# Encoder layer on eight cores: x loaded as channels by tokens with its norm applied behind the products, attention and memory roots as steps of their own, attention steps spaced wider

## The chip, the cores and the metric

The kernel runs on one Trainium2 chip, as one program on all 8 cores. The cores don't exchange anything; each computes the output of its own 64 tokens of 512 and recomputes what it needs of the others. The metric is the device time in microseconds of the slowest core; lower is better. Engines are called PE (TensorE), DVE (VectorE), ACT (ScalarE), POOL (GpSimd) and SP (SyncE, which here only issues DMAs).

## What is computed

One encoder layer, cut to what matters here:

```python
h = rmsnorm(x, norm_mix_g)                       # x: 512 tokens x 1024 channels
aq, ak, av, dq, dk, dv, dz, db, da, mq, gates = split(h @ w_in)
y_attn = windowed_gqa(rmsnorm(aq), rmsnorm(ak), av, sink, rel_table)
qkv = silu(dwconv5(concat(dq, dk, dv), dn_conv_w))        # then l2norm of q and k
y_dn = rmsnorm(gated_delta(forward) + gated_delta(backward), out_g) * silu(dz)
y_mem = cross_attention(rmsnorm(mq), rmsnorm(mem) @ mem_w_kv)
x = x + (sum of sigmoid(gate_b) * (y_b @ w_br_b)) @ w_out
x = x + W_down(silu(a) * b),  [a|b] = dwconv3(rmsnorm(x) @ ffn_w_up)
# rmsnorm(x, g) = x * rsqrt(mean(x * x, over channels) + eps) * g
```

## The kernel before

Every core holds 548 token columns (`XW`): its own 64 tokens with borders, and seven pieces of 68 of the other cores. The order of the work is one list of steps, written by `walk_order()`. Each engine walks this same list and does its own part of each step, in that order; semaphores join the parts. So where a step stands in the list decides what is queued behind it on every engine. `pieces(key)` are the parts of one product with a block of weights; `PARTS` says in how many parts a product is cut. Behind the opening, `walk_order()` lays two sequences into each other: the lane (`decs`, `dec`, `levw`, `levy`, `uw`, `mn`, `chain`: the chunked delta rule, a chain of small 64x64 products with DVE steps between them) and `fill` (pieces of the large products with the small steps of attention and memory), by weights in `WEIGHTS`.

The opening, before the change. SP (line 743) issues in this order: the first tile of x, the gain `g_mix` spread to all partitions, the first 329 KB of the constants (with the identity), the other four tiles of x, the parameters, five units of weights, the rest of the constants. PE waits once for the constants with the identity before it walks the list:

```python
            pe.wait_ge(ident_in, 16)        # L1161
            for st in order:
```

A tile of x is 128 tokens by 1024 channels. Step `xn` squares it and sums on ACT (L1528), takes the root (ACT L1424, DVE L1734) and scales it on DVE (L1816). Step `x` turns it on PE (`transposes`, L841) into channels by tokens; ACT writes the high part `hT_hi` (L1538), DVE the low part `hT_lo` (L1756). Products with full precision are made of three products of such parts: high by high, low by high, high by low weights (L951). The weights of these products are split in the same way: ACT writes `w_hi` (L1401), DVE `w_lo` (L1695). POOL makes `ho` and `he` (the own tokens in one float, L2144, L2147) and `hkey_hi`, `hkey_lo` (L2159).

Then come eight products `("dn", 0)` to `("dn", 7)` of 48 matmuls of 274 columns each, two PSUM banks per product out of four (`G_N`), so product c+2 needs the banks of product c. `product_out` empties them: ACT writes the middle tap of the convolution into `dnc` (L1457), DVE adds four taps per bank straight from PSUM (L1768) and frees the banks with the last one, ACT applies silu (`silu_of`). Behind them stand the small product `bap` (L914), emptied by ACT into `baT`, and `zq`, whose matmuls (L881, L885) use `ho` and `he`. `akv` (L957) follows, then the lane begins.

In the attention part, step `anorm` sums the squares of queries and of three groups of keys on DVE and takes their root on ACT at the same step, so ACT waits there for DVE; `mqnorm` and `("mknorm", 1)` likewise. Attention steps (`attn_s`, `attn_m`, `attn_e`, `attn_d`, `attn_p`, `attn_o`) follow one another with one half unit of the gate products between two of them.

Weights are streamed as 512 KB units through a ring of `RAW_N` = 5 places and four areas added as memory comes free (`AREAS_FREE`): behind `mkv`, behind `attn_o` 1 and `mout`, behind the last `chain`, behind `uw` 0. SP issues the load of a unit when the one before it in its place has been used, strictly in order.

Of the kernel before, what the change touches and what calls it, by code (L numbers as in the profile page):

```python
# [16 lines left out]
CORES = 8  # L17
D, SEQ, P = 1024, 512, 128
KT = D // P
# [27 lines left out]
XW = 548  # L47
BANK_W = XW // 2
CONV_W = BANK_W - 2 * HALO
XT = 5  # L50
# [10 lines left out]
X_COL = [0] + [OWN_W + P * t for t in range(XT - 1)]  # L61
X_N = [OWN_W] + [P] * (XT - 2) + [XW - OWN_W - P * (XT - 2)]
# [149 lines left out]
D_FILLS = {"x": 2, "mx": 2, "baT": 1, "gates_b": 1, "nat": 1, "kT": 5, "dqT": 1, "qss": 1, "x2ss": 1, "bias_a": 1, "aT": 3, "attn_s": 4, "attn_p": 3, "attn_o": 1,  # L212
# [27 lines left out]
PARTS = {"mkv": 6} | {kind: 2 for kind in OWN_KINDS}  # L240
# [52 lines left out]
def walk_order():  # L293

    order = [("xn", 0), ("xn", 1), ("x", 0), ("xn", 2), ("x", 1), ("xn", 3), ("x", 2), ("xn", 4), ("x", 3), ("x", 4), ("hown",), ("hkey",)]
    for c in range(8):
        order += pieces("dn", c)
        order += {0: [("bias_a",)], 2: [("mxn", 0)], 3: [("mxn", 1)], 4: [("mx", 0)], 5: [("mx", 1)]}.get(c, [])
# [8 lines left out]
    fill = sum(([a, b] for a, b in zip(big, small)), []) + big[len(small):] + [("anorm",)]  # L307
    first = halves("mkv", 0)
    fill += first[0:2] + [("anorm2",)] + first[2:4] + [("mqnorm",)] + first[4:6] + [("mqnorm2",)] + first[6:]
    fill += others[0:1] + [("mknorm", 0)] + others[1:2] + [("mknorm", 1)] + others[2:4] + [("mknorm", 2)] + others[4:5] + [("qss",)] + others[5:7] + [("qn",)] + others[7:]  # L310
# [5 lines left out]
    fill += sum(([a, b] for a, b in zip(others, attention)), []) + others[len(attention):] + [("zT",), ("edge_p",)]  # L316
# [114 lines left out]
FIRST_SPLITS = [ORDER.index(st) for st in (("x", 3), ("x", 4), ("hkey",))]  # L431
# [8 lines left out]
def encoder_layer(nc, W, out, stop=None):  # L440
# [7 lines left out]
    with ctx:  # L448
# [59 lines left out]
        xt = place("xt", [P, XT, D], x0)  # L508
# [3 lines left out]
        dnc0 = at_end[0]  # L512
        dnc = after("dnc", [P, 3, XW])
# [17 lines left out]
        g_mix = place("g_mix", [P, D], dnc0)  # L531
        scr = after("scr", [P, D])
# [27 lines left out]
        hkey_lo = after("hkey_lo", [P, KT, 2, P], R)  # L560
        bias = place("bias", [T, AH, KEYS], bias0)
# [11 lines left out]
        tg = after("tg", [P, 2, 2, RES_W])  # L573
        here = at_end[0]
# [39 lines left out]
        def param(name, i=0, n=1, rows=slice(0, P)):  # L614
# [10 lines left out]
        x_in = [signal(f"x_in{t}") for t in range(XT)]  # L625
        ident_in, gmix_in, params_in, consts_in, mem_in, gmem_in, ba_in, table_in, bias_out, bias_in, xo_in, gffn_in, stored = (signal(n) for n in (
            "ident_in", "gmix_in", "params_in", "consts_in", "mem_in", "gmem_in", "ba_in", "table_in", "bias_out", "bias_in", "xo_in", "gffn_in", "stored"))
        table_ready, ss_made, var_made, sqrt_made, x_scaled, m_scaled, part_hi, hown_made = (signal(n) for n in (
            "table_ready", "ss_made", "var_made", "sqrt_made", "x_scaled", "m_scaled", "part_hi", "hown_made"))
# [114 lines left out]
        def _(sync):  # L744
# [4 lines left out]
            for t in range(1, XT):  # L749
                sync.dma_start(xt[:, t, :], W["xs"][t]).then_inc(x_in[t], 16)  # L750
# [1571 lines left out]
```

## Time and profile before

| | |
|---|---|
| time, median of 3 runs | 468.15 us (467.83 to 468.22) |
| the profiled execution | 467.94 us; its slowest core, number 4, spans 466.2 us |
| spans of the eight cores | 452.1 to 466.2 us |
| PE busy | 410.3 us (88%) |
| DVE, ACT, POOL busy | 224.6, 143.4, 71.4 us |
| DMA | 85.07 MB, mean 182 GB/s |

The page cuts the span into 40 slices of 11.65 us; these are its digits for PE and DMA (busy tenths):

```
PE   1579999978798699999999889888798799999996
DMA  8983212363144122239241127943699999999921
```

PE is hardly busy in the first two slices, has small gaps in slices 9 to 14 and 21 to 31, and is full at the end. The DMA engines are full in the opening and from slice 28 to slice 37. A busy PE isn't PE at its peak: a matmul of 274 columns takes about 0.13 us of PE at the 2.4 GHz level of its clock and 0.23 us at 1.2 GHz.

### The profile page before, as it was taken

The page shows a single profiled execution, that of the slowest core. Times are in us where ns is not written, and L with a number is a line of the kernel's source. Part 1 is how long each engine was busy: PE and PEld are TensorE (multiplying, and loading weights), DVE is VectorE, ACT ScalarE, POOL GpSimd, SP SyncE. Part 2 cuts the span into 40 slices and gives each one's busy share as a digit, 9 for nine tenths or more (in the row PEclk, how much of TensorE's full clock was granted, in tenths as well). Part 3 has the DMA queues.
Part 4 walks back from the last instruction along what each step waited for, and adds up shares of the span by engine and source line. Part 5 has one row for each costly group of instructions (what it writes and reads, how often), then busy time and mean ns, then how long its engine had stood idle before and what let it go on. Part 6 is the DMA issues. An engine that isn't in the chain of part 4 may idle for free.

```text
span 466.2 us, 14734 instructions; the slowest of 8 cores (452.1 to 466.2 us)
## 1 busy us (share of the span) xinstructions
PE 410.3 (88%) x6582; PEld 267.5 (57%) x6582; DVE 224.6 (48%) x491; ACT 143.4 (31%) x314; POOL 71.4 (15%) x76
## 2 busy tenths in 40 slices
PE   1579999978798699999999889888798799999996
PEld 1479999438544477776556555547455554444531
DVE  1766896317614587853595652355413110333430
ACT  3734782336442343131232130100003122433420
POOL 0250000022510060143541144000000000000000
PEclk9999999998989799999999999999899989999999
DMA  8983212363144122239241127943699999999921
GB/s 181 328 297 103 92 54 82 128 210 116 47 158 160 48 91 92 93 92 278 102 136 49 53 88 245 373 155 94 219 315 316 355 313 332 331 342 315 380 110 24
DMA packets 23705, 85.07 MB, mean 182 GB/s; under 512 B 2627, under 2 KB 3419, under 8 KB 23515
## 3 DMA queue, kind: packets, MB, share of 16 engines
q1 hardware_dynamic: 23643, 84.14, 54.9%
q8 instruction: 52, 0.85, 0.8%
q14 instruction: 10, 0.08, 0.1%
HBM read 83.85 MB, written 0.27 MB: 180 GB/s over the span
## 4 chain that ended last, share of the span: by engine, by line
PE 73%; DVE 11%; issue 6%; DMA 5%; ACT 4%; SPq 0%; DVEq 0%; ACTq 0%
PE g_bank L881 15%; PE g_bank L951 11%; PE g_bank L885 8%; PE g_bank L961 5%; PE d_bank L1033 4%; PE d_bank L1047 4%; PE g_bank L864 4%; PE g_bank L871 3%; PE d_bank L841 3%; DMA raw<-in_stream 2%; DMA xt<-in_xs 2%; PE g_bank L873 2%; PE d_bank L849 1%; PE d_bank L1110 1%; DVE sc L1946 1%
## 5 line engine op out<-in xcount | busy, mean ns | idle before, releaser
L1047 PEld LDWEIGHTS d_bank<-wx,yx 64*64 64x64 f32 x768 | 25.5, 138 | 23.8 <-issue 22.3
L1047 PE MATMUL d_bank<-wx,yx 64*64 64x64 f32 x768 | 28.9, 225 | 9.3 <-DVE wx L2007 6.7
L1768 DVE SCALAR_TENSOR_TENSOR dnc<-g_bank,par,dnc 128x270 f32<-128x270 f32 x64 | 29.0, 494 | 14.6 <-ACT dnc L1457 13.7
L1695 DVE TENSOR_TENSOR w_lo<-raw,w_hi 128x1024 fp32r<-128x1024 f32 x18 | 23.1, 1288 | 25.8 <-ACT w_hi L1401 25.8
L881 PE MATMUL g_bank<-raw,ho 128*32 128x512 f32 x232 | 32.1, 612 | 2.1 <-DVE dnc L1768 1.1
L1033 PEld LDWEIGHTS d_bank<-yx,nn 64*64 64x64 f32 x800 | 25.4, 134 | 11.7 <-issue 9.6
L2019 DVE TENSOR_TENSOR yx<-yx,d_bank 128x512 f32<-128x512 f32 x24 | 16.5, 686 | 30.2 <-PE d_bank L1051 25.0
L1033 PE MATMUL d_bank<-yx,nn 64*64 64x64 f32 x800 | 28.7, 221 | 0.4 <-DVE yx L2019 0.2
L951 PE MATMUL g_bank<-hT_hi,w_hi 128*128 128x274 f32 x128 | 27.8, 300 | 1.3 <-DVE hT_lo L1756 1.3
L2007 DVE TENSOR_TENSOR wx<-d_bank,cst 128x512 f32<-128x512 f32 x25 | 17.2, 687 | 24.1 <-PE d_bank L1033 24.1
L2094 DVE SCALAR_TENSOR_TENSOR u_c<-d_bank,par,u_c 128x64 f32<-128x64 f32 x44 | 9.5, 277 | 39.7 <-ACT u_c L1669 39.7
L951 PE MATMUL g_bank<-hT_lo,w_hi 128*128 128x274 f32 x128 | 27.6, 297 | 0.0
L951 PE MATMUL g_bank<-hT_hi,w_lo 128*128 128x274 f32 x128 | 27.2, 295 | 0.0
L1051 PE MATMUL d_bank<-yx,wx 64*64 64x64 f32 x640 | 24.5, 226 | 1.5 <-issue 1.5
L1401 ACT CAST w_hi<-raw 128x1024 fp32r<-128x1024 f32 x18 | 18.7, 1046 | 21.9 <-DMA raw<-in_stream 11.5
L841 PE MATMUL d_bank<-cst,xt 128*128 128x128 f32 x40 | 9.8, 426 | 16.7 <-DVE xt L1816 16.7
L951 PEld LDWEIGHTS g_bank<-hT_hi,w_hi 128*128 128x128 f32 x128 | 20.9, 196 | 2.3 <-DVE hT_lo L1756 1.7
L1051 PEld LDWEIGHTS d_bank<-yx,wx 64*64 64x64 f32 x640 | 21.3, 139 | 0.1
L951 PEld LDWEIGHTS g_bank<-hT_lo,w_hi 128*128 128x128 f32 x128 | 21.1, 197 | 0.0
L951 PEld LDWEIGHTS g_bank<-hT_hi,w_lo 128*128 128x128 f32 x128 | 21.0, 195 | 0.0
L885 PE MATMUL g_bank<-raw,he 128*32 128x256 f32 x232 | 18.7, 387 | 0.0
L1669 ACT ACTIVATE u_c<-d_bank,par 128x64 f32<-128x64 f32 x44 | 14.2, 402 | 14.2 <-PE d_bank L852 14.2
(428 smaller groups left out, 838.2 us busy)
## 6 DMA issues: line engine op xcount, KB each, us to landing
raw<-in_stream SPq DMA_DIRECT2D x67, 512.0 KB, 4.5
raw_more<-in_stream SPq DMA_DIRECT2D x29, 512.0 KB, 8.7
raw_late<-in_stream SPq DMA_DIRECT2D x21, 512.0 KB, 10.0
raw_hi<-in_stream SPq DMA_DIRECT2D x18, 512.0 KB, 9.1
raw_chain<-in_stream SPq DMA_DIRECT2D x9, 512.0 KB, 8.8
xt<-in_xs SPq DMA_DIRECT2D x5, 512.0 KB, 11.0
cst<-in_consts SPq DMA_DIRECT2D x1, 1519.5 KB, 18.2
mx<-in_mem SPq DMA_DIRECT2D x1, 1024.0 KB, 7.8
```

The source lines that it names most:

```text
L841: last = nc.tensor.transpose(bank[:, i * rows:(i + 1) * rows], src, perm)
L864: last = mm(bank[OWN * h + q:OWN * h + q + 32, :], act_[:, kt, q:q + 32], w[:, 512 * h:512 * h + 512], start=first, stop=final)
L881: last = mm(bank[OWN * h + q:OWN * h + q + 32, :], own[:, q:q + 32], w[:, 512 * h:512 * h + 512], start=first, stop=final)
L885: last = mm(beside[32 * j:32 * j + 32, 0:256].rearrange("p (g c) -> p g c", g=2), borders, columns[:, j // 2, j % 2], start=first, stop=final)
L951: last = mm(banks[b][:, 0:BANK_W], w[:, k, :], x_[:, kt, b * BANK_W:(b + 1) * BANK_W], start=start, stop=stop)
L961: last = mm(banks[b][:, :], x_[:, kt, b * P:(b + 1) * P], w[:, k, :], start=start, stop=stop)
L1033: last = mm(bank[half_rows[1 - g], h * CHUNK:(h + 1) * CHUNK], nn[half_rows[g], b, h, :], yx[half_rows[g], b, 1, h, :], start=True, stop=True)
L1047: last = mm(banks[0][half_rows[1 - g], cols], yx[r, b, 0, h, :], wx[r, b, h, :], start=True, stop=True)
L1051: last = mm(banks[1][r, cols], wx[r, b, h, :], yx[r, b, 0, h, :], start=True, stop=True)
L1401: copy(hi_of(u), raw_of(u)).then_inc(hi_made, 1)
L1695: v.tensor_tensor(lo_of(u), raw_of(u), hi_of(u).bitcast(F), ALU.subtract).then_inc(lo_made, 1)
L1768: ins = v.scalar_tensor_tensor(y, g_filled(fg + b)[:, j:j + n], param("conv", j * 12 + (c + 4) % 12), y, ALU.mult, ALU.add)
```

## The change

x is laid out by the host as channels by tokens, `[128, 8 + 8 * 548]`, with the gain in the first 8 columns, and loaded in four parts (`X_LOADS`) with no spread copy of the gain. ACT writes `hT_hi` as x times the gain, DVE `hT_lo`, both straight from the loaded tile, with no root and no transposes. The root of the mean square, one number per token, is made beside the first two products: squares on ACT and POOL (`x_sq`), their sum over channels with products by a tile of ones (steps `ssa`, `ssb`), ACT's Sqrt and DVE's reciprocal into `rs`. Everything that reads the products is multiplied by `rs` behind them: DVE multiplies each bank of a `dn` product into `dnq` and frees the bank there, and the taps of the convolution then read `dnq` over 544 columns at once; `baT` is written by DVE; `ho` and `he` are multiplied on POOL; `akv` is scaled by ACT with three columns that step `ssk` turns. A `dn` product is cut into three parts. A split product now waits for the high part of its weights first and for the low part at its first use. SP puts unit 0 behind the first part of x and units 1 and 2 ahead of the constants and parameters. The squares of the keys become steps `akvsq`, and the three roots of ACT become steps `root`, some pieces behind their sums. `attn_d` and `attn_p` get two half units of gate products ahead of them in place of one. `bias_a`, `mxn` and `mx` move back by a product or more.

The diff, cut to its core:

```diff
-PARTS = {"mkv": 6} | {kind: 2 for kind in OWN_KINDS}
+PARTS = {"dn": 3, "mkv": 6} | {kind: 2 for kind in OWN_KINDS}
...
-    order = [("xn", 0), ("xn", 1), ("x", 0), ("xn", 2), ("x", 1), ("xn", 3), ("x", 2), ("xn", 4), ("x", 3), ("x", 4), ("hown",), ("hkey",)]
-    for c in range(8):
+    one = pieces("dn", 1)
+    order = [("xs", 0), ("xs", 1), ("xs", 2), ("xs", 3)] + pieces("dn", 0) + one[:1] + [("ssa",)] + one[1:2] + [("ssb",), ("hown",), ("hkey",)] + one[2:]
+    for c in range(2, 8):
         order += pieces("dn", c)
-        order += {0: [("bias_a",)], 2: [("mxn", 0)], 3: [("mxn", 1)], 4: [("mx", 0)], 5: [("mx", 1)]}.get(c, [])
+        order += {2: [("ssk",)], 3: [("bias_a",), ("mxn", 0)], 4: [("mxn", 1)], 5: [("mx", 0)], 6: [("mx", 1)]}.get(c, [])
...
+    squares_a = [("akvsq", kg) for kg in range(3)]
+    fill = sum(([a, b] for a, b in zip(big, small)), []) + sum(([a, b] for a, b in zip(big[len(small):], squares_a)), []) + big[len(small) + 3:] + [("anorm",)]
     first = halves("mkv", 0)
-    fill += first[0:2] + [("anorm2",)] + first[2:4] + [("mqnorm",)] + first[4:6] + [("mqnorm2",)] + first[6:]
+    fill += first[0:2] + [("root", "a")] + first[2:3] + [("anorm2",)] + first[3:4] + [("mqnorm",)] + first[4:6] + [("root", "mq")] + first[6:7] + [("mqnorm2",)] + first[7:]
...
-    fill += sum(([a, b] for a, b in zip(others, attention)), []) + others[len(attention):] + [("zT",), ("edge_p",)]
+    for step in attention:
+        n = 2 if step[0] in ("attn_p", "attn_d") else 1
+        fill += others[:n] + [step]
+        del others[:n]
+    fill += others + [("zT",), ("edge_p",)]
...
+            for t in range(X_LOADS):
+                cols = slice(0 if t == 0 else X_AT + 2 * XW * t, X_AT + 2 * XW * (t + 1))
+                sync.dma_start(xt[:, cols], W["xs"][:, cols]).then_inc(x_in[t], 16)
+                if t == 0:
+                    load_unit(0)
+            for u in (1, 2):
+                load_unit(u)
+            sync.dma_start(cst[:, 0:ident], W["consts"][:, 0:ident]).then_inc(ident_in, 16)
+            sync.dma_start(par[:], W["params"]).then_inc(params_in, 16)
+            for u in range(3, done):
                 load_unit(u)
...
-                pe.wait_ge(lo_made, SPLIT_NTH[u])
+                pe.wait_ge(hi_made, SPLIT_NTH[u])
...
+                elif kind == "ssa":
+                    banks = [d_claim(f + b) for b in range(2)]
+                    pe.wait_ge(ones_made, 1)
+                    pe.wait_ge(x_sq_pool, 2)
+                    pe.wait_ge(x_sq_act, 2)
+                    for b in range(2):
+                        for k in range(KT):
+                            g = k % 4
+                            last = mm(banks[b][32 * g:32 * g + 32, 0:BANK_W], ones[:, 0:32], x_sq[:, k, b * BANK_W:(b + 1) * BANK_W], start=(k < 4), stop=(k >= 4))
+                        last.then_inc(d_full, 1)
+                elif kind == "ssb":
+                    for b in range(2):
+                        bank = d_claim(f + b)
+                        evacuated(D_FIRST[("ssa",)] + b)
+                        for q in half_rows:
+                            last = mm(bank[q, 0:BANK_W], ones[:, 0:CHUNK], ss_part[:, b * BANK_W:(b + 1) * BANK_W], start=True, stop=True)
+                        last.then_inc(d_full, 1)
...
+                    for k in (2 * t, 2 * t + 1):
+                        activation(hT_hi[:, k, :], x_of(k), ACT.Identity, scale=xt[:, k:k + 1]).then_inc(part_hi, 1)
...
+                elif kind == "ssb":
+                    for b in range(2):
+                        act.wait_ge(d_free[(f + b) % D_N], (f + b) // D_N + 1)
+                    activation(rs[:], rs[:], ACT.Sqrt).then_inc(rs_root, 1)
+                    product_out(("dn", 0))
...
+                    for b in range(2):
+                        cols = slice(b * BANK_W, (b + 1) * BANK_W)
+                        ins = v.tensor_tensor(dnq[:, cols], g_filled(fg + b)[:, 0:BANK_W], rs[:, cols], ALU.mult)
+                        ins.then_inc(g_free[(fg + b) % G_N], 1)
+                    dve.wait_ge(tap_made, c + 1)
                     for j in (0, 1, 3, 4):
...
+                        ins = v.scalar_tensor_tensor(y, dnq[:, j:j + CONV_W], param("conv", j * 12 + (c + 4) % 12), y, ALU.mult, ALU.add)
...
+                elif kind == "ssb":
+                    for b in range(2):
+
+                        ins = v.tensor_scalar(rs[:, b * BANK_W:(b + 1) * BANK_W], filled(f + b)[:, 0:BANK_W], 1.0 / (32 * D), EPS, ALU.mult, ALU.add)
+                        free(ins, f + b)
+                    dve.wait_ge(rs_root, 1)
+                    v.reciprocal(rs[:], rs[:]).then_inc(rs_made, 1)
+                    dve.wait_ge(rs_made, 1)
+                    dve.wait_ge(params_in, 16)
+                    product_out(("dn", 0))
...
+                elif kind == "akvsq":
+                    kg = a[0]
+                    if kg == 0:
+                        link(v.memset(st_a[:], 1.0))
+                    g_evacuated(G_FIRST[("akv",)] + kg)
+                    squares(st_a[:, AH + 2 * kg:AH + 2 * kg + 2], akv_n[:, kg, 0:ATTN_KV], AD, room)
```

## Rows read from the trace of the kernel before

**Rows 1.** The page: its first line, and busy us (share) xinstructions of PE.

```profile
span 466.2 us, 14734 instructions; the slowest of 8 cores (452.1 to 466.2 us)
PE 410.3 (88%) x6582; PEld 267.5 (57%) x6582; DVE 224.6 (48%) x491; ACT 143.4 (31%) x314; POOL 71.4 (15%) x76
```

**Rows 2.** SP's queue in the timeline (start, duration), and two DMAs' us to landing.

```profile
1.66 0.43 SPq L748 DMA_DIRECT2D cst<-in_consts  x1
...
cst<-in_consts SPq DMA_DIRECT2D x1, 329.0 KB, 8.5
...
g_mix<-in_norm_mix_g SPq DMA_DIRECT2D x1, 512.0 KB, 7.6
```

**Rows 3.** Stretches of 1 us: busy us of engines, granted clock, DMA share, GB/s.

```profile
2.00:3.00 1.00, 0.00 (x0) 0.00 (x0) 0.00 (x0) 0.02 (x1) 0.00 (x0) 1.00 0.77 279
...
6.00:7.00 1.00, 0.00 (x0) 0.00 (x0) 0.00 (x0) 0.97 (x2) 0.00 (x0) 1.00 0.53 78
...
18.00:19.00 1.00, 0.50 (x3) 0.50 (x4) 1.00 (x3) 0.90 (x2) 0.76 (x2) 1.00 0.98 311
```

**Rows 4.** The chain of work that ended last, in order of time: start, us.

```profile
27.82 8.09 PE g_bank L951 x48
...
36.65 24.71 PE g_bank L951 x192
...
98.25 4.95 DMA raw<-in_stream
```

**Rows 5.** PE's timeline: start, us, matmuls, and idle time before with its releaser.

```profile
27.82 0.80 PE L951 MATMUL g_bank<-hT_hi,w_hi 128*128 128x274 f32 x2 [1.32 <-DVE hT_lo L1756]
...
31.92 0.41 PE L951 MATMUL g_bank<-hT_hi,w_hi 128*128 128x274 f32 x2
...
81.43 0.67 PE L914 MATMUL g_bank<-hT_hi,w_ba 128*32 128x274 f32 x8
81.92 0.65 PE L914 MATMUL g_bank<-hT_lo,w_ba 128*32 128x274 f32 x8
...
86.48 1.06 PE L881 MATMUL g_bank<-raw,ho 128*32 128x512 f32 x8 [1.15 <-DVE dnc L1768]
```

**Rows 6.** A stretch just before the ring's third area comes free, columns as in rows 3.

```profile
320.00:325.00 5.00, 3.86 (x117) 3.51 (x112) 4.15 (x8) 0.00 (x0) 0.00 (x0) 1.00 0.02 5
```

**Rows 7.** Groups by line and shape: count, busy us, mean ns, idle before.

```profile
L1528 ACT ACTIVATE scr<-xt 128x1024 f32<-128x1024 f32 x5 | 5.3, 1060 | 7.4 <-DMA xt<-in_xs 7.4
...
L1756 DVE TENSOR_TENSOR hT_lo<-d_bank,hT_hi 128x280 fp32r<-128x280 f32 x2 | 0.8, 442 | 0.0
...
L1768 DVE SCALAR_TENSOR_TENSOR dnc<-g_bank,par,dnc 128x270 f32<-128x270 f32 x64 | 29.0, 494 | 14.6 <-ACT dnc L1457 13.7
...
L1882 DVE RECIPROCAL qsq<-qsq 128x264 f32<-128x264 f32 x1 | 1.8, 1794 | 0.0
```

**Rows 8.** DVE's timeline: start, us, instruction.

```profile
16.45 1.99 DVE L1816 SCALAR_TENSOR_TENSOR xt<-xt,st_x,g_mix 128x1024 f32<-128x1024 f32 x1
...
20.18 1.28 DVE L1816 SCALAR_TENSOR_TENSOR xt<-xt,st_x,g_mix 128x1024 f32<-128x1024 f32 x1
...
155.58 0.29 DVE L1749 TENSOR_TENSOR room<-akv_n 128x128 f32<-128x128 f32 x1
```

**Rows 9.** Stretches of 1 us behind two waits of PE, columns as in rows 3.

```profile
108.00:109.00 1.00, 1.00 (x7) 1.00 (x6) 0.97 (x3) 1.00 (x1) 0.00 (x0) 0.50 0.00 0
...
158.00:159.00 1.00, 0.45 (x17) 0.48 (x20) 0.29 (x1) 0.00 (x0) 0.00 (x0) 0.50 0.00 0
...
163.00:164.00 1.00, 1.00 (x3) 0.34 (x1) 0.30 (x1) 0.98 (x2) 0.00 (x0) 0.50 0.48 82
```

**Rows 10.** Waits of PE from 138 to 200 us: total, times, longest.

```profile
PE d_bank L1047 <- DVE wx L2007: 4.9, 2, 4.1
```

**Rows 11.** A stretch inside the attention steps, columns as in rows 3.

```profile
240.00:250.00 10.00, 8.53 (x208) 6.23 (x208) 8.68 (x18) 3.33 (x11) 4.68 (x5) 1.00 0.27 97
```

**Rows 12.** The eight cores: the slowest one's span and mean granted clock.

```profile
core 4: 466.2 us, clock 0.977
```

More of the change, by code:

```diff
@@ L211 @@
 G_FREES = {"akv": 3} | {kind: 1 for kind in OWN_KINDS}
-D_FILLS = {"x": 2, "mx": 2, "baT": 1, "gates_b": 1, "nat": 1, "kT": 5, "dqT": 1, "qss": 1, "x2ss": 1, "bias_a": 1, "aT": 3, "attn_s": 4, "attn_p": 3, "attn_o": 1,
+D_FILLS = {"ssa": 2, "ssb": 2, "ssk": 1, "mx": 2, "baT": 1, "gates_b": 1, "nat": 1, "kT": 5, "dqT": 1, "qss": 1, "x2ss": 1, "bias_a": 1, "aT": 3, "attn_s": 4, "attn_p": 3, "attn_o": 1,
            "mqT": 1, "mkT": 2, "mscore": 2, "mtrans": 2, "mout": 1, "decs": 1, "dec": 2, "mn": 2, "edge_k": 1, "edge_q": 1,
@@ L768, in _ @@
             done = min(RAW_N, n_units)
-            for u in range(done):
+            for t in range(X_LOADS):
[8 more added lines that the diff above has]
+            for u in range(3, done):
                 load_unit(u)
@@ L1517, in product_out @@
                     g_done(ins, fg)
+            act.wait_ge(ones_made, 1)
+            activation(st_x[:, 19:20], ones[:, 0:1], ACT.Sqrt)
             for place_, st in enumerate(order):
@@ L1562, in _ @@
                 elif kind == "dnnorm":
[L1563 removed]
+                    root(st_d[:, 0:TILES, :], st)
                 elif kind == "dqT":
@@ L2248, in rows_of, with own_inputs @@
     return out
-def own_inputs(x, core):
-    out = np.zeros((XT, P, D), x.dtype)
-    out[0, :OWN_W] = rows_of(x, OWN * core - 1 - HALO, OWN_W)
-    rest = np.concatenate([rows_of(x, first - HALO, PIECE) for first, _ in places(core)])
-    out[1:].reshape(-1, D)[:len(rest)] = rest
+def own_inputs(x, g, core):
+    rows = np.concatenate([rows_of(x, OWN * core - 1 - HALO, OWN_W)] + [rows_of(x, first - HALO, PIECE) for first, _ in places(core)])
+    out = np.zeros((P, X_AT + KT * XW), x.dtype)
+    out[:, :X_AT] = g.reshape(KT, P).T
+    out[:, X_AT:].reshape(P, KT, XW)[:, :, :len(rows)] = rows.T.reshape(KT, P, len(rows)).transpose(1, 0, 2)
     return out
@@ L2313 @@
     shared["g_res"] = residual_tiles(np.broadcast_to(g, (T, D)))
-    maps = [dict(shared, xs=own_inputs(x, c), x_res=residual_tiles(rows_of(x, OWN * c - 1, T)), consts=CONSTS[c]) for c in range(CORES)]
+    maps = [dict(shared, xs=own_inputs(x, np.asarray(inputs["norm_mix_g"]), c), x_res=residual_tiles(rows_of(x, OWN * c - 1, T)), consts=CONSTS[c]) for c in range(CORES)]
     nc = _bacc.Bacc("TRN2", target_bir_lowering=False, num_devices=CORES)
```

218 lines of the change are left out of this document (107 added, 111 removed).

## The prediction, made before the changed kernel was run

> **What bounds the kernel now.** I read the page first: PE is busy for 88% of 466.2 us [rows 1], so time is to be had where PE idles or runs slowly, and nowhere else. The page's 40 slices put most of that in the opening. So next come SP's queue, DMA by microseconds, the chain of waits and PE's timeline. The constants with the identity are issued at 1.66 us and land 8.5 us later; the gain spread to all partitions takes 7.6 us to land [rows 2]. While that copy is under way DMA moves 78 GB/s, where it moved 279 before and 311 later [rows 3]. The norm, the transposes and the split of five tiles of x follow, and the first of the eight `dn` products starts at 27.82 us [rows 4]. It takes 8.1 us, since its first pairs of matmuls are slow (first start 27.82, the fast pitch from 31.92 on [rows 5]); from 36.65 on four products take 24.7 us, 6.18 each [rows 4]. Behind the eight, PE waits 1.15 us for a bank that DVE's taps hold [rows 5]. Before `akv` it waits 3.5 us for ACT, which stands behind a weight unit that PE's own progress released [rows 4].
>
> From 120 us on PE is bound by its own work, with some gaps, weighed below. The tail is another matter: from 330 to 444 us the page's DMA digits are 9, so there the weight stream sets the pace. What it still has to bring at 330 depends on how full the ring is, and the ring is full then: in 320 to 325 us DMA moves 5 GB/s [rows 6]. Hence what PE saves before 330 us moves the start of this stream and the end alike, one for one, while a gap of PE closed behind 330 is worth little.
>
> **The first product.** The change takes away roots, scaling, 40 transposes and the gain's slow copy. It leaves PE's wait for the identity at L1161, ahead of the whole list, though no step needs the identity before `ssk`; and SP now puts these constants behind x and three units of weights. So I sum bytes, not engine work. Four parts of x are 2.25 MB, three units 1.57, the constants 0.34: 4.16 MB. At 3.0 us some 0.34 MB have come in (279 GB/s for one us, a little before), the rest at about 325 (279 and 311 in rows 3, up to 350 in neighbours) takes 11.8 us; with 0.6 us to land it is 15.4 us. Bounds: 14.2 at 360 GB/s, 17 at 285. Is x ready by then? Its last part lands near 11.1 us. ACT squares one pair of channel tiles (1060 ns for 1024 columns [rows 7], so 1.1) and makes two high parts (0.6 each), DVE two low parts (442 ns for 280 columns from PSUM [rows 7], 0.7 for 548): 14.2 us, and PE wants that last pair only seven eighths into the product. The identity is the gate, with over 5 us of cover behind it. The first product starts 12.4 us earlier than at 27.82.
>
> **Up to the third product.** The first product takes 8.1 us, as before (cold as before; slow throughout would add 2.85): 23.5. A third of product 1 is 2.05: 25.55. `ssa` is 16 matmuls of 274 columns on four column groups; four of these take 0.49 us in `bap` (81.43 to 81.92 [rows 5]), so 1.96: 27.5. Another third: 29.55. `ssb`, four matmuls on two halves, 0.98: 30.5. The last third hides some of the root's chain and ends at 32.6. The chain from 30.5: the mean on DVE for the second bank 0.45 (the 442 ns row), Sqrt on 548 columns 0.6 (from the 1060 row; the same table as Square and Identity, so no table load is due), the reciprocal. This is the term that is easily overlooked: 1794 ns for 264 columns [rows 7] is 6.8 ns a column where other DVE work takes 1.2, so 3.6 us for 548. Then two multiplications free the banks, 0.88. With the semaphores the banks of product 0 come free at 36.3, and product 2, which must wait for them, starts there: PE stands for 3.7 us. Before, it started at 36.65 + 6.18 = 42.8. So 6.5 of the 12.4 us are left.
>
> That stall costs more than its length. Behind PE's 3.5 us wait before `akv` the granted clock is 0.50 at 108 us, the 1.2 GHz level, and behind a 4.1 us wait it is 0.50 at 158 and still at 163 [rows 9]. The first stretch lasts some 3.4 us and costs half of that, 1.7; the second about 6 us, 3.0. I take 1.7 behind the new stall (bounds 0 and 3.0). `ssk`, five tiny matmuls, 0.3. The opening comes to -6.5 + 1.7 + 0.3 = -4.5 us.
>
> **The other products.** DVE's work in one is two multiplications 0.88 and four taps over 544 columns 0.7 each, 3.7 us, against eight of 494 ns [rows 7], 3.95; a weight's low part is 1.23 in both. Either is under 6.18, so PE covers it; uncovered, the two or three products that also carry memory steps (1.6 more) would cost 0.5 each, and the slack of the next takes it back. Banks now come free before the taps: the 1.15 us wait at `zq` [rows 5] goes. `baT` comes from DVE behind the last taps and PE meets it sooner; I keep 0.8 (bounds 0 and 1.15). The rest of the chain to `akv` starts from PE's uses and keeps its length, since ACT's copies, not the low weights, end that wait: 0 for the high-part-first rule (bounds -1.2, 0). POOL multiplies `ho` and `he` again, 2.7 us, hidden 40 us ahead of their use. On SP the memory loads wait for `ssa`'s banks, near 28 us as now. The added squares: 2.2 and 1.1 us on ACT, two pairs on POOL, done near 16 us, 9 us ahead of `ssa`.
>
> **Roots and spacing.** PE waits 4.1 us once for `wx` (4.9 in two waits) [rows 10]: DVE stands in the squares of `anorm`. Three key groups of two instructions leave that step, 0.29 and some 0.04 each [rows 8], 1.95 us in all, into DVE's idle time before. PE's wait shrinks by about 2.2, and of the 3.0 us of slow clock behind it I give back 1.3: -3.5 (bounds -1 and -7.1, the whole wait and its slow clock). ACT's own waits at the roots, freed now, end no wait of PE. In 240 to 250 us PE lacks 1.5 us with DVE busy for 8.7 of 10 [rows 11], in 260 to 280 another 3.1: it waits for steps of attention. Wider spacing moves no work off DVE, so I take 1.5 of 4.6 (bounds 0 and -3.5). The price: `attn_o` 1 comes some four half units later, and the ring's second area with it; the load burst behind it then starts up to 8 us late. Its cover is DMA's slack between 305 and 330 us, some 17 us in sum, of which rows 6 is the clearest stretch. Cost nothing; without cover, one us per us.
>
> **Sum.** -4.5 - 0.8 - 3.5 - 1.5 = -10.3 us. The profiled execution took 467.94 us, 1.7 more than its span, and lies 0.2 under the median of 468.15; so 468.15 - 10.3 = 457.8. Core 4 is the slowest [rows 12], but every core has the same opening, so I don't expect the maximum to hide it.
>
> **Rivals.**
> - A: only the opening and `zq` pay (-5.3), since DVE in the lane merely shifts its load: 462.8. For it: DVE's 8.7 of 10 us in rows 11. Against: the 4.1 us wait has one plain cause.
> - B: no slow clock behind the stall (-1.7) nor before `akv` (-1.7), and the wait for `wx` gone with all its slow clock (-3.6 more): 450.8. For it: PE is idle for short times elsewhere at full clock. Against: both long waits were followed by 0.50 [rows 9].
> - C: POOL against DVE. The same DVE instruction took 1.99 us with POOL at work beside it and 1.28 without [rows 8]; before, the taps read PSUM, now both inputs lie in SBUF, just while POOL multiplies `ho`, `he` (2.7) and copies `hkey` (6.7). If DVE is held up for all 9.4 us, the banks of product 1 come free at 36.3 + 4.5 + 9.4 = 50.2 instead of by 44.0, when PE asks for them: +6.1, 463.9. By the row's factor of 1.55 it is 2.5 us and covered.
>  The Trainium skill ("SBUF - State Buffer", "SBUF: two separate sides") says that VectorE with two SBUF inputs and GpSimd take their shared port pair in turns, each for a whole instruction; by that rule C is what happens, at its full price.
> - D: PE's clock stays at the low level through the first two products: 2.85 + 6.15 more, `ssa` and `ssb` double (2.9), the dip of 1.7 already in it: +10.2, 468.0, no change.
> - E, slower: the new layout of x is read in runs of 8.7 KB per partition from rows of 17.6 KB. If these reads go as slowly as the gain's copy (78 GB/s in rows 3, about 100 over its length), 2.25 MB take 22.5 us instead of 6.9, the identity lands at 31.0 and the end is at 473.4. It decides from 130 GB/s down. Against: the runs are longer than x's 4 KB rows of now.
>
> **How the numbers follow.** Forecast 0.50, own range 453.5 to 461.5; A 0.20, B 0.13, C 0.06, D 0.04, E 0.07. The range goes from 450 to 465: it takes in A, C and B's centre, leaves out D, E and B's lower half, 0.17, and covers the identity's 14.2 to 17. A measurement of this kernel tells some 0.2% (0.9 us) from no change. Faster: forecast, A, B, C, 0.89; same: D, 0.04; slower: E, 0.07.
>
> **What would show it.** PE's first matmul near 15.4 us, released by the constants' DMA and not by x; a reciprocal of 128x548 of 3.6 us on the chain; PE idle near 32 to 36 us, released by DVE's `dnq`, with a granted clock of 0.50 behind it; product 2 near 36.3; no wait at `zq`; a wait for `wx` of some 2 us near 145 us; DMA share near 1 from about 320 us on. A first matmul before 14 or behind 17, or no stall at product 2, would make the opening's sum wrong; a tail whose DMA pauses would break the one-for-one rule.

## The result, and the profile after

The changed kernel takes 472.55 us (median of 4 runs, 471.76 to 473.61), the kernel before 467.99 in the same series: ratio 1.0110, 95% interval 1.0072 to 1.0148. It is slower, by some 5 us, where 10.3 less were forecast; the range (450 to 465) doesn't hold it. The profiled execution took 472.19 us. The page's lines that answer to [rows 1]:

```profile
span 470.4 us, 14675 instructions; the slowest of 8 cores (463.6 to 470.4 us)
...
PE 408.6 (87%) x6592; PEld 266.2 (57%) x6592; DVE 230.3 (49%) x465; ACT 140.1 (30%) x292; POOL 80.5 (17%) x82
```

PE is busy for 1.7 us less than before, in a longer span. The loss lies in the first hundred microseconds. All longer waits of PE on core 4 there (total, times, longest):

```profile
PE g_bank L977 <- DMA cst<-in_consts: 17.8, 1, 17.8
PE g_bank L977 <- DVE dnq L1814: 3.5, 1, 3.5
PE d_bank L1242 <- DVE baT L1829: 3.4, 1, 3.4
PE g_bank L983 <- ACT q_n L1510: 2.9, 1, 2.9
PE d_bank L1380 <- DVE edge L2028: 1.6, 1, 1.6
PE g_bank L901 <- DVE dnq L1814: 1.1, 1, 1.1
```

The first two were forecast, the first one 2.4 us shorter. The 3.4 us for `baT` are new, and the wait at `zq` is still there (1.15 before [rows 5]). PE's timeline at these places:

```profile
17.83 0.82 PE L977 MATMUL g_bank<-hT_hi,w_hi 128*128 128x274 f32 x2 [17.83 <-DMA cst<-in_consts]
...
24.25 0.42 PE L977 MATMUL g_bank<-hT_hi,w_lo 128*128 128x274 f32 x2
...
40.07 0.50 PE L977 MATMUL g_bank<-hT_hi,w_hi 128*128 128x274 f32 x2 [3.54 <-DVE dnq L1814]
...
86.97 1.07 PE L901 MATMUL g_bank<-raw,ho 128*32 128x512 f32 x8 [1.12 <-DVE dnq L1814]
...
91.87 1.91 PE L1242 MATMUL d_bank<-cst,baT 128*128 128x32 f32 x10 [3.40 <-DVE baT L1829]
```

The slow pairs last from 17.83 to 24.25, 6.4 us; before, from 27.82 to 31.92, 4.1 [rows 5]. Product 2 starts at 40.07, where 42.8 was the time before and 36.3 the forecast. Behind each of the two long waits the granted clock falls to its 1.2 GHz level (stretches of 1 us, columns as in [rows 3]):

```profile
43.00:44.00 1.00, 1.00 (x6) 1.00 (x6) 0.96 (x2) 0.00 (x0) 1.00 (x2) 0.50 0.06 25
46.00:47.00 1.00, 1.00 (x10) 1.00 (x9) 0.47 (x1) 0.98 (x2) 1.00 (x3) 1.00 0.00 0
...
93.00:94.00 1.00, 1.00 (x8) 0.84 (x11) 0.00 (x0) 0.19 (x1) 0.00 (x0) 0.50 0.00 0
97.00:98.00 1.00, 1.00 (x14) 1.00 (x10) 0.00 (x0) 0.00 (x0) 0.00 (x0) 0.50 0.56 111
```

The second of these stretches, 93 to 99 us, costs PE 3 us beside the 3.4 of waiting. Why `baT` is late stands in DVE's timeline (start, us, instruction, idle time before it with its releaser):

```profile
35.56 3.58 DVE L1877 RECIPROCAL rs<-rs 128x548 f32<-128x548 f32 x1 [0.79 <-ACT rs L1579]
39.17 0.79 DVE L1814 TENSOR_TENSOR dnq<-g_bank,rs 128x274 f32<-128x274 f32 x2
...
65.11 0.78 DVE L1814 TENSOR_TENSOR dnq<-g_bank,rs 128x274 f32<-128x274 f32 x2
66.79 3.25 DVE L1818 SCALAR_TENSOR_TENSOR dnc<-dnq,par,dnc 128x544 f32<-128x544 f32 x4 [0.90 <-ACT dnc L1500]
69.96 1.22 DVE L1740 TENSOR_TENSOR w_lo<-raw,w_hi 128x1024 fp32r<-128x1024 f32 x1
...
72.44 0.16 DVE L1779 RECIPROCAL st_x<-st_x 128x1 f32<-128x1 f32 x1 [1.20 <-ACT st_x L1469]
72.64 1.29 DVE L1886 SCALAR_TENSOR_TENSOR mx<-mx,st_x,g_mem 128x1024 f32<-128x1024 f32 x1
73.84 0.79 DVE L1814 TENSOR_TENSOR dnq<-g_bank,rs 128x274 f32<-128x274 f32 x2
...
78.69 1.28 DVE L1801 TENSOR_TENSOR memT_lo<-d_bank,memT_hi 128x512 fp32r<-128x512 f32 x2
79.89 0.78 DVE L1814 TENSOR_TENSOR dnq<-g_bank,rs 128x274 f32<-128x274 f32 x2
...
85.93 0.78 DVE L1814 TENSOR_TENSOR dnq<-g_bank,rs 128x274 f32<-128x274 f32 x2
87.61 3.25 DVE L1818 SCALAR_TENSOR_TENSOR dnc<-dnq,par,dnc 128x544 f32<-128x544 f32 x4 [0.90 <-ACT dnc L1500]
...
91.05 0.68 DVE L1829 TENSOR_TENSOR baT<-g_bank,rs 128x192 f32<-128x192 f32 x2
```

One product is 0.79 (root) + 0.90 (waiting for ACT's middle tap) + 3.25 (four taps) + 1.22 (a weight's low part) = 6.16 us, as long as PE's 6.18. With a memory norm (step `mxn`) it is 7.8 and, the second time, 8.7 (65.11 to 73.84), 1.20 of it waiting for ACT's root; with a step `mx` in place of a low part it is 6.05 (73.84 to 79.89). So DVE, whose list of products can only begin at the root, at 39.17, needs 6.7 us a product in the mean (seven up to 85.93), and takes up the eighth at 85.93, 4.0 us after PE has finished it at 81.9. DVE has become the bound of this stage, and `baT` stands at the end of its list.

How the lag travels, in medians over the eight cores (us; start of PE's transposes of `dns`, of its transposes of `akv_n`, and the last start on `hn`, close to the end). The kernels of the experiments are in it too:

| kernel | ratio to before | `dns` | `akv_n` | `hn` |
|---|---|---|---|---|
| before | 1 | 90.7 | 211.1 | 439.2 |
| changed | 1.0110 | 96.6 | 215.5 | 443.1 |
| opening alone, order as before | 1.0168 | 96.4 | 217.7 | 445.5 |
| opening alone, six steps weighed | 1.0354 | 96.6 | 221.6 | 455.1 |
| spacing back | 1.0190 | 96.3 | 215.4 | 448.9 |
| spacing back, no weight | 1.0165 | 96.5 | 215.7 | 443.4 |
| before + squares, roots, spacing | 1.0023 | 89.1 | 209.6 | |
| before + squares, roots, no weight | 0.9954 | 89.7 | 208.5 | 438.4 |
| `baT` ahead of the taps | 1.0022 | 90.3 | 209.9 | 437.2 |
| split ahead of the taps | 1.0047 | 91.3 | 209.8 | 436.1 |
| two taps less | 1.0012 | 89.5 | 208.8 | |
| reciprocal left out | 1.0057 | 93.2 | 212.2 | |
| no gate | 0.9950 | 88.2 | 207.6 | 434.6 |
| three mends | 0.9872 | 81.7 | 201.2 | 429.8 |
| three mends, sums earlier | 0.9748 | 78.0 | 197.1 | 425.5 |

One hundredth of the ratio is 4.7 us; two ratios that differ by less than about 0.6 hundredths (2.8 us) can't be told apart by their intervals. A ratio goes by the slowest core, a row of the table by the middle ones, so the two can differ by a few us. Three entries are left out, since some cores of that profiled execution ran disturbed in its later part.

### The profile page after: what moved, and what is told of

Same layout as the page of the kernel before. It is cut to its first block and busy times, and to the rows that moved or that the text cites. A ratio compares the mean times of both kernels' runs of the same rounds, so it can differ in the third digit from the quotient of the medians.

```text
span 470.4 us, 14675 instructions; the slowest of 8 cores (463.6 to 470.4 us)
## 1 busy us (share of the span) xinstructions
PE 408.6 (87%) x6592; PEld 266.2 (57%) x6592; DVE 230.3 (49%) x465; ACT 140.1 (30%) x292; POOL 80.5 (17%) x82
## 5 line engine op out<-in xcount | busy, mean ns | idle before, releaser
L977 PE MATMUL g_bank<-hT_hi,w_hi 128*128 128x274 f32 x128 | 29.1, 311 | 21.4 <-DMA cst<-in_consts 17.8
L977 PEld LDWEIGHTS g_bank<-hT_hi,w_hi 128*128 128x128 f32 x128 | 21.8, 205 | 22.2 <-DMA cst<-in_consts 17.8
L901 PE MATMUL g_bank<-raw,ho 128*32 128x512 f32 x224 | 30.7, 621 | 1.1 <-DVE dnq L1814 1.1
L1818 DVE SCALAR_TENSOR_TENSOR dnc<-dnq,par,dnc 128x544 f32<-128x544 f32 x32 | 26.3, 823 | 8.0 <-ACT dnc L1500 7.2
L977 PE MATMUL g_bank<-hT_lo,w_hi 128*128 128x274 f32 x128 | 28.7, 308 | 0.0
L977 PE MATMUL g_bank<-hT_hi,w_lo 128*128 128x274 f32 x128 | 28.3, 305 | 0.0
L977 PEld LDWEIGHTS g_bank<-hT_lo,w_hi 128*128 128x128 f32 x128 | 22.1, 206 | 0.4 <-issue 0.4
L2269 POOL TENSOR_TENSOR dec<-dec,cst 128x512 f32<-128x512 f32 x5 | 5.5, 1092 | 55.5 <-ACT dec L1680 55.5
## 6 DMA issues: line engine op xcount, KB each, us to landing
raw_hi<-in_stream SPq DMA_DIRECT2D x18, 512.0 KB, 10.3
raw_chain<-in_stream SPq DMA_DIRECT2D x9, 512.0 KB, 11.2
```

Source lines behind the costliest of these rows:

```text
L901: last = mm(bank[OWN * h + q:OWN * h + q + 32, :], own[:, q:q + 32], w[:, 512 * h:512 * h + 512], start=first, stop=final)
L977: last = mm(banks[b][:, 0:BANK_W], w[:, k, :], x_[:, kt, b * BANK_W:(b + 1) * BANK_W], start=start, stop=stop)
L1818: ins = v.scalar_tensor_tensor(y, dnq[:, j:j + CONV_W], param("conv", j * 12 + (c + 4) % 12), y, ALU.mult, ALU.add)
```

## The experiments

**The opening alone.** The edit puts one attention step per half unit again, and the squares and roots directly beside the sums that they belong to.

```diff
-        n = 2 if step[0] in ("attn_p", "attn_d") else 1
+        n = 1
-    ... + [("root", "a")] + first[2:3] + [("anorm2",)] ...
+    ... + squares_a + [("anorm",), ("root", "a")] ...
```

> The new opening alone: spacing and the steps of squares and roots stand as in the kernel before. Theory 1, VectorE has become the bound of the dn stage and the loss is made there: the time is above that of the kernel before, at 471 to 475 us, and PE's wait for baT near 90 us is 3.4 us as in the changed kernel. Theory 2, the opening pays as forecast (by 5 us) and the attention steps lose it: 461 to 464 us.

Measured: ratio 1.0354 (1.0314 to 1.0394), 485.6 us, far above either theory. `baT`'s wait is 3.4 us as expected, and `dns` comes at 96.6 as in the changed kernel; behind it 12.0 us more than in the changed kernel are lost up to `hn` (455.1 to 443.1), 6.1 of them before `akv_n`. What neither theory had seen: the planner gives each step without an entry in `WEIGHTS` 0.4, the six new steps (`akvsq` three times, `root` three times) too, so all products from `am` on shift against the solver's steps. The experiment had not undone that.

> The new opening alone once more, now with the very order of steps that the kernel before has from the attention queries on. The run before it kept the six new steps in the list, and each weighs 0.4 in the planner's sum, so the products stood otherwise among the solver's steps. Theory A, that shift of the order cost the 485.6 us: here the time is 470 to 476 us. Theory B, the opening itself brings 15 us or more in the solver: 483 to 488 us again.

Here the six steps are dropped from the list and done inside the old ones, and the order from `dqT` on is the order of before. Measured: 1.0168 (1.0127 to 1.0209). Theory A holds: the shift alone cost 1.86 hundredths, 8.7 us. And theory 1 holds for the opening: `dns` is 5.7 us late and the end 6.3 us late (445.5 to 439.2), one for one. The opening alone is 7.9 us slower by the ratio, where the prediction had it 5.3 faster.

**The attention steps alone, on the kernel before.**

> The kernel before with the steps of squares and roots and the wider spacing, and nothing of the new opening. Forecast of the prediction: 5.0 us less, 463 us. Theory 1: the squares save about 2 us near 145 us and the spacing gives nothing, 466 to 468 us. Theory 2, these steps lose: 474 us or more.

Measured: 1.0023 (0.9993 to 1.0053): no gain. Waits of PE from 125 to 300 us on core 4, first three of this kernel:

```profile
PE d_bank L1273 <- DVE sc L1948: 4.3, 1, 4.3
PE d_bank L1052 <- DVE wx L2009: 3.3, 3, 1.9
PE d_bank L1038 <- DVE yx L2021: 1.8, 2, 1.3
```

The wait of 4.1 us for `wx` [rows 10] is down to 1.9, and 4.3 us for the scores (`sc`, times the sum's inverse) are new. The changed kernel has the same new wait, so it comes from these steps, not from the opening. The wait alone doesn't decide the time: the fastest kernel below has it too, with the same 4.3 us.

> The changed kernel with one step of attention per half unit again, as before. If the wider spacing brought the new wait of 4.3 us for the scores and the loss of 1.9 us between 212 and 326 us: 469 to 471.5 us, and PE's wait for sc falls under 1 us. If spacing is without effect: 472.5 us within 0.7. If it paid 1.5 us as predicted: 474 us.

Measured: 1.0190 (1.0152 to 1.0229), 477.4 us. All three expectations fell: the wait for `sc` only goes from 4.3 to 3.3, and without the wider spacing the kernel is 3.7 us slower. In this order the spacing pays more than the 1.5 us predicted.

```diff
-WEIGHTS = {... "attn_p": 1.3, "attn_o": 1.5,
+WEIGHTS = {... "attn_p": 1.3, "attn_o": 1.5, "akvsq": 0, "root": 0,
```

> The changed kernel with the spacing of before and the six new steps at weight 0 in the planner's sum instead of 0.4, so the products stand among the solver's steps nearly as before; the squares keep their own places. Theory, the shift of the order costs and the squares pay: 2 to 4 us under the 477.4 of the run that differs only by the weights, and about 2 under the 475.9 of the clean opening, so 473 to 475. Rival, the weights are without effect and the difference between the two runs of the opening alone has another cause: 477 us or more.

(The spacing is that of before here too.) Measured: 1.0165 (1.010 to 1.023), 475.8 us. By the slowest core the gain over the run before is inside the intervals; in the middle cores it is 5.5 us at `hn` (448.9 to 443.4), and PE's wait for `sc` is back at 0.7. So the new wait belongs to the shift by the weights.

> The kernel before with the squares of the keys and the roots as steps of their own, at weight 0 in the planner's sum, spacing and opening as before. The prediction's term: 3.5 us less, so 464.5 (PE's wait of 4.1 us for wx falls to about 2). Rival, the squares only move VectorE's work and what is won by 190 us is lost by 310: within 1 us of the kernel before.

Measured: 0.9954 (0.9919 to 0.9989): 2.2 us faster. Its waits from 125 to 300 us:

```profile
PE d_bank L1048 <- DVE wx L2005: 4.5, 3, 2.0
PE d_bank L1023 <- POOL nm L2221: 3.4, 3, 2.3
```

The longest wait for `wx` is 2.0, as predicted (4.5 us in all, 6.5 before in this window); waits for POOL's `nm` come in its place, 3.4 us in all, the longest 2.3 (0.8 before). The prediction's term of 3.5 is 2.2 us by the ratio (0.5 to 3.8 by its interval).

**DVE as the bound of the dn stage.** Four edits attack it from different sides.

```diff
-  (dn 7) root multiplications; four taps    (bap) baT
+  (dn 7) root multiplications               (bap) baT; four taps
```

> The changed kernel with one order changed on VectorE: baT's multiplications go ahead of the four taps of the eighth product. Theory 1 (VectorE runs behind, PE waits 3.4 us for baT and then 6 us at the low clock): the wait shrinks by the 3.2 us of taps to about 0.3, the clock stays at its high level behind it, and the time falls by 3 to 6 us, to 466.5 to 469.5. Rival (the wait is bound by PE's own bap product or by contention for SBUF, not by the queue in front): the wait stays above 2.5 us and the time within 1 us of 472.5. Rival 2 (the taps pushed back are then awaited by the transposes): the wait moves to the transposes of dns and the time falls by less than 1.5 us.

Measured: 1.0022 (0.9987 to 1.0058), 4.1 us off the changed kernel. No wait for `baT` is left on cores 4 and 7, the granted clock on core 4 is 1.00 at 91, 93, 95 and 97 us, `dns` comes 6.3 us earlier. Theory 1 holds; nothing waits for the pushed taps.

```diff
-  ACT: tap, silu, high part      DVE: root, (wait) taps, low part
+  ACT: high part, tap, silu      DVE: root, low part, taps
```

> The changed kernel; in each product ScalarE makes the next unit's high part ahead of its tap, and VectorE the low part between the multiplication by the root and its taps, so VectorE works where it waited 0.90 us for ScalarE's tap. Same work. Theory 1: 5 products with a split each save VectorE some 0.65 us, 3.2 in all, PE's wait for baT falls from 3.4 to under 1 us, and the time by 3 to 6 us, to 466.5 to 469.5. Rival, the 0.90 us are not on the path: the wait stays at 3 us or more and the time within 1 us of 472.5.

Measured: 1.0047 (1.0006 to 1.0088), 3.0 us off. The wait for `baT` is 1.5 to 1.8 us on the eight cores (1.8 on core 4) instead of 3.4, more than the one expected, since the last products have no split behind them to fill ACT's 0.90. The clock still falls on cores 1 and 4, where the wait is 1.7 and 1.8 us (0.50 at 91 us); on the six others, at 1.5 to 1.6, it stays at 1.00. The 0.90 us are on the path.

> The changed kernel with two of VectorE's four taps left out of each of the eight products (their part of the convolution is missing from the output), which takes 1.6 us off VectorE in each. Theory 1, VectorE is the bound of the dn stage: PE's wait for baT goes, the clock stays high behind it, the transposes of dns come by 90.5 us instead of 96.4, and the time falls by 5 to 7 us, to 465.5 to 467.5. Rival, the stage is bound by PE and its clock: transposes within 1 us of 96.4 and the time within 1 us of 472.5.

Measured: 1.0012 (0.9971 to 1.0053), 4.6 us off; the wait is gone and `dns` comes at 89.5. An order of instructions and less work give the same, so it is DVE's list and not SBUF that made PE wait.

> The changed kernel with VectorE's reciprocal of the root taken over 8 of the 548 columns (the others keep the root itself, so the output is not the reference's), which takes 3.5 us out of the chain ahead of the third product. Theory 1: PE's stall of 3.5 us and the low clock behind it go, VectorE's queue starts 3.5 us earlier, and since it bounds the stage the transposes of dns come 3.5 to 5 us earlier; 467.5 to 469 us. Rival, PE's slow clock only moves elsewhere: the transposes gain under 2 us and the time stays above 471.

Measured: 1.0057 (1.0011 to 1.0104), 2.5 us off, which the intervals don't tell from no gain. PE's stall at product 2 is gone, and the wait for `baT` is still 3.4: DVE's list starts earlier by as much as PE's. `dns` gains 3.4, as forecast.

**The start.**

```diff
-            pe.wait_ge(ident_in, 16)
             for st in order:
```

> The changed kernel without PE's wait for the identity ahead of the whole list (the first step that uses it has its own). The first matmul then starts when the first parts of x are ready, near 12 us instead of 17.8. Theory 1: the root chain and VectorE's whole queue start earlier by as much, 3 to 5 us, and the time falls by 3 to 5 us, to 467.5 to 469.5; PE's wait for baT stays at 3.4 us. Rival, x's last parts (landed at 13.2 us) stretch the first product and the root chain shifts by less than 1.5 us: 471 to 472.5 us.

Measured: 0.9950 (0.9915 to 0.9986): one removed line takes 7.5 us, more than forecast, since the first matmul comes even earlier than the 12 us (waits on core 4):

```profile
PE g_bank L977 <- ACT w_hi L1445: 7.4, 1, 7.4
PE g_bank L977 <- DVE dnq L1813: 3.5, 1, 3.5
PE d_bank L1241 <- DVE baT L1828: 3.4, 1, 3.4
```

It now waits for the first weight unit's high part, 7.4 us instead of 17.8; x's later parts follow in the slow clock's shadow. `baT`'s wait is unchanged at 3.4, as expected.

> The changed kernel with 96 small matmuls on a tile of ones ahead of PE's wait for the identity; they are never read. In the changed kernel the granted clock is low for the first 6.1 us of the first product, in the kernel before, where transposes ran ahead of it, for 3.8 us. If PE's idle time is what brings the low clock: the first product is short of the slow pitch from the start or nearly, its end comes 2 to 3 us earlier, VectorE's queue with it, and the time falls by 2 to 3 us, to 469.5 to 470.5. If the low clock comes with the start of the products whatever ran before: no change, within 0.7 us of 472.5.

Measured: 1.0123 (1.0058 to 1.0188), no gain in time; inconclusive for the end, not for the clock. The small matmuls end at 14.4 us, the identity landed 1.2 us later in this run, and after 4.66 us of idling the slow pairs last 4.3 us instead of 6.4.

**Together.** The three edits (no gate, split ahead of the taps, `baT` ahead of the last taps):

> The changed kernel with three edits at once: no wait for the identity ahead of the list, split ahead of the taps, baT's multiplications ahead of the last taps. Theory 1, VectorE's queue bounds the dn stage: transposes of dns by 84 us (96.4 in the changed kernel, 87.8 without the gate alone), and a time of 462 to 465 us, under the kernel before by 3 to 6. Rival, the first edit alone carries the gain and the others only move the wait: 466 to 467.5 us.

Measured: 0.9872 (0.979 to 0.9955), 461.5 us, 6 us under the kernel before. `dns` comes at 81.7, 14.9 earlier than in the changed kernel. Then `ssa` goes ahead of the second product:

```diff
-pieces("dn", 0) + one[:1] + [("ssa",)] + one[1:2] + [("ssb",), ...] + one[2:]
+pieces("dn", 0) + [("ssa",)] + one[:1] + [("ssb",), ...] + one[1:]
```

> The kernel with three mends, and ssa ahead of the second product instead of behind its first third, ssb one third earlier. If the root chain ahead of the third product is the bound there: PE's stall of 3.5 us falls to about 1.5, the low clock behind it goes, VectorE's queue starts 2 us earlier and the time falls by 2 to 4 us below the kernel with three mends (461.5), to 458 to 459.5. Rival, the squares or x's low parts are then awaited by ssa: less than 1 us.

Measured: 0.9748 (0.9707 to 0.9789), 457.0 us: 5.8 us less again and with the next one the fastest of all, 2.5% under the kernel before. Two of its waits on core 4 up to 125 us:

```profile
PE g_bank L977 <- ACT w_hi L1445: 7.8, 1, 7.8
...
PE g_bank L977 <- DVE dnq L1825: 1.5, 1, 1.5
```

and the stretches of 1 us behind that stall:

```profile
30.00:31.00 1.00, 1.00 (x10) 1.00 (x9) 0.75 (x1) 1.00 (x2) 0.94 (x3) 1.00 1.02 369
32.00:33.00 1.00, 1.00 (x10) 1.00 (x10) 0.96 (x2) 0.00 (x0) 1.00 (x2) 1.00 0.97 352
```

1.5 us of idling leave the clock at 1.00, where 3.5 brought 0.50.

> The same with 48 small matmuls on a tile of ones at the head of PE's list, never read. Without them the first product starts with PE idle for 7 to 9 us. If the idle time brings the low clock: the first product ends 1 to 2 us earlier, and 1 us of it is seen at the end, 457 to 458.5. Rival, the first product is paced by the low parts of x and not by PE's clock, or the next gap brings the low clock instead: no change against the kernel without them.

Measured: 0.9752 (0.9716 to 0.9787), the same. The fast pitch is there from the second pair on, and PE then stands at x:

```profile
0.94 8.30 PE L1186 MATMUL d_bank<-ones 128*32 128x64 f32 x96 [0.94 <-POOL ones L2206]
9.22 0.52 PE L977 MATMUL g_bank<-hT_hi,w_hi 128*128 128x274 f32 x2
9.58 0.42 PE L977 MATMUL g_bank<-hT_lo,w_hi 128*128 128x274 f32 x2
...
15.05 0.52 PE L977 MATMUL g_bank<-hT_lo,w_hi 128*128 128x274 f32 x2 [1.20 <-DVE hT_lo L1883]
```

So PE's work ahead of the products does take the slow clock away, and the low parts of x are the next bound, right behind.

> The kernel of c2_sums_earlier with the six new steps at weight 0 in the planner's sum. If the shift of the order costs also behind the wider spacing: 2 us or more less than that kernel. If the wider spacing has already taken it back: no change; if spacing and shift belong together, it is 2 us or more slower.

Measured: 0.9869 (0.9818 to 0.992), 461.3 us: 5.7 us slower than with the weights. With the wider spacing the shift of the order pays in this kernel; a fast kernel without the wider spacing wasn't run, so that the two belong together isn't shown.

## Why the prediction was wrong

**The step that failed** is in "The other products": "Either is under 6.18, so PE covers it; uncovered, the two or three products that also carry memory steps (1.6 more) would cost 0.5 each, and the slack of the next takes it back." There was no slack: PE doesn't cover DVE's list. I had 0.88 + 2.8 + 1.23 = 4.9 us per product; DVE has 6.16, for two reasons. The taps take 0.81 us each over 544 columns and not 0.7; and DVE stands 0.90 us in each product until ACT's middle tap is there, since both now start from `dnq`, which DVE has only just written (before, ACT took its tap straight from PSUM). Two of the memory steps make a product 1.6 and 2.6 us longer than 6.16, no product behind takes that back, and DVE ends 4.0 us behind PE. So the forecast gain of 0.8 at `zq` stayed away (wait 1.1 instead of 1.15), a wait of 3.4 us for `baT` came, and a low clock worth 3.0 us behind it: 7.2 us, 6.1 of them before `dns` starts at 96.4, in the middle of the slow stretch. The reordering and the shortened list each took 4 us or more back, the earlier split 3.

**The opening's sum** had the waits right, was off in two sizes and left one step out. PE's first matmul is released by the identity, as said, at 17.8 instead of 15.4. I summed 4.16 MB at 325 GB/s; up to 17.8 us DMA moved some 4.7 MB, at about 295 from 3 us on:

```profile
GB/s 0 0 106 277 351 375 318 103 175 275 269 269 286 327 286 321 337 333 344 318 313 295 319 276 388 338 332 385 346 324 357 341 212 86 7 0 0 0 0 22
```

(40 slices of 0.75 us from 0 to 30: the first 24, times 0.75.) The first three units, x and the constants are 4.16 MB, so 0.5 MB of what was issued behind them (two more units, from 5.6 us on) had moved before the last byte of the constants landed. By these numbers 1.2 us of the 2.4 come from the rate and as much from these bytes. The slow clock at the start lasts 6.4 us instead of the assumed 4.1, and the likely reason is that PE had stood still for 17.8 us where before it had done transposes with gaps of 1.6 us in the mean (small matmuls ahead shorten the slow stretch or take it away, as the two experiments with them show). Together product 2 starts at 40.07 and not at 36.3: 3.8 us. Its stall, 3.5 (forecast 3.7), the reciprocal, 3.58 (3.6), `ssa`, 2.05 (1.96), and the low clock behind it, 41 to 44.4 us or 1.7 (1.7), are near the forecast. The step left out is `bias_a`. It stood ahead of the second product, inside the 42.8 us that I compared with, and stands behind the third now, inside what comes after:

```profile
35.84 0.81 PE L1189 MATMUL d_bank<-cst,btab 33*8 33x388 f32 x2
36.58 0.52 PE L951 MATMUL g_bank<-hT_hi,w_hi 128*128 128x274 f32 x2
```

That was the kernel before; this is the changed one:

```profile
54.75 0.81 PE L1234 MATMUL d_bank<-cst,btab 33*8 33x388 f32 x2
55.50 0.52 PE L977 MATMUL g_bank<-hT_hi,w_hi 128*128 128x274 f32 x2
```

`bias_a` costs 0.75 us; `ssk` takes 0.57 instead of 0.3. So 3.8 + 1.0 + 6.1 = 10.9 of the 11.2 us between the forecast for `dns` (-5.3) and the measured +5.9 are accounted for.

**`akv`** at 0 was right: PE's wait is 2.9 us on core 4 (3.5 before), and 3.55 in the median of the eight cores both before and after. What ends it is ACT's `q_n` on six cores before and on all eight after; on core 4 of the kernel before the trace names DVE's `w_lo`.

**Roots**: -3.5 forecast, -2.2 by the ratio in the kernel before, with the weights at 0; the wait for `wx` went to 2.0 as said. In the new opening the same steps, also at weight 0, gave nothing by the ratio (1.0165 against 1.0168). All attention steps together gave the changed kernel 2.7 us (1.0110 against the opening's 1.0168), where 5.0 were forecast. **Spacing**: -1.5 forecast by DVE's load; what the step missed is that the change also moves every product behind `am` by adding six steps of weight 0.4. In the new opening with this shift the spacing is worth 3.7 us; in the kernel before, spacing and shift together turn 0.9954 into 1.0023, 3.2 us worse; with the mended opening and the wider spacing the shift is worth 5.7 us. A part of this is PE's clock. Between 100 and 330 us the granted clock falls short of full speed by 10.2 us (stretches of 5 us, each times one minus its clock, median of the cores) in the kernel before with spacing and shift and by 5.4 without; by 10.2 in the changed kernel with the spacing back and by 6.0 with the shift gone too; in the fastest kernel by 7.6, and by 10.2 without the shift. So an order is worth what its gaps do to the clock as well. Why the same shift makes fewer slow stretches in one kernel and more in another isn't settled by these runs.

**The rivals.** C, POOL against DVE, is small: while POOL casts `hkey`, the four taps take 3.95 us instead of 3.25. The casts are slowed more, from 0.62 to 1.11 us (shortest, median, longest in ns; the last of `hkey_lo` again has taps beside it):

```profile
40.87 3.95 DVE L1818 SCALAR_TENSOR_TENSOR dnc<-dnq,par,dnc 128x544 f32<-128x544 f32 x4 [0.90 <-ACT dnc L1500]
...
L2222 POOL CAST hkey_hi<-hT_hi x4: 1103/1108/1115, 41.0 to 44.2; 128x512 fp32r<-128x512 f32 x4
L2222 POOL CAST hkey_lo<-hT_lo x4: 617/618/1111, 45.2 to 46.9; 128x512 fp32r<-128x512 f32 x4
```

For DVE that is 1.2 us in two products (the next one's taps take 3.75), not 9.4; it is a part of the 4.0 us by which DVE's list ends late. The Trainium skill ("SBUF — State Buffer", "SBUF: two separate sides") has the two engines take their shared port pair in turns, a whole instruction each; by that rule a tap and a cast would take 0.79 + 0.62 = 1.41 us, and the trace has one of each every 1.06 us (41.0 to 44.2, four casts): the two engines do hold each other up, but by less than whole turns. E is out: from 2.3 to 13.5 us, while x loads, DMA moves 287 GB/s in the mean (15 slices of the line above); its parts of x are also read in runs of 4.4 KB per partition (548 KB over 128), not of 8.7 as the prediction says. D is out, B too: both long waits brought the low clock. A's number, 462.8, was too low as well, because it took the opening's gain for sure. The cause that decided, DVE as the bound of the stage, was not among the rivals; the numbers for it, 0.494 us per tap of 270 columns against four of 544, were in [rows 7].

The tail's rule, one for one, held: `dns` to `hn`, +5.7 and +6.3 with the opening alone, -12.7 and -13.7 in the fastest kernel. The full stretch of the weight stream moves along on core 4: the DMA share reaches 0.94 in 330 to 335 us before, 0.82 in 335 to 340 in the changed kernel, 1.01 in 315 to 320 in the fastest, each time after a stretch at 0.30 or less. In the changed kernel it comes 15 us later than the 320 forecast.

## What to carry to other kernels

When a scaling is put behind a product, write down the list of the engine that does it, with the waits inside (here 0.90 us eight times) and with the guests (memory steps, splits), and compare its sum with the product's time: "under" by a fifth on paper was "equal" on the chip, and the whole stage ran at that engine's pace. What other engines need soonest goes first in that list: `baT` ahead of the taps was worth 4 us with no work saved. A wait at the head of a list should be for what the next step reads; here, with the load moved back in the queue, leaving the wait where it was cost 7.5 us. And where a planner spreads steps by weights, a step of no length with a default weight is an edit of the whole order, so undo that too when one part is tested alone.

## What was unexpected of the hardware

- PE at work on small matmuls up to 9.2 us ran its first product at the fast pitch from the second pair on (0.42 us); with a gap of 4.66 us behind such work the slow pitch lasted 4.3 us; with nothing ahead for 17.8 us, 6.4 us.
- A stall of 1.5 us left the granted clock at 1.00 on all eight cores; on core 4 of the changed kernel 3.4 and 3.5 us brought 0.50 for 6 and 3.5 us. With the split ahead of the taps the cores part: waits of 1.5 to 1.6 us left six at 1.00, waits of 1.7 and 1.8 brought 0.50 on two.
- DVE taps and POOL casts, both reading SBUF, slowed each other: 0.79 to 1.02 us a tap, 0.62 to 1.11 us a cast.
- A DVE tap over 544 columns from SBUF is 823 ns in the mean, 1.5 ns a column; from PSUM over 270 columns it was 494, 1.8 a column [rows 7]. Half as many, twice as long instructions saved 17%, not the fixed costs I had hoped for.
